# Rows of the weight blocks and of x by feature 5 KB apart in memory in place of 4 KB

### What does this kernel compute?

```python
h = rms_norm(x, g_mix)
q_a, k_a, v_a, z_a, q_b, k_b, v_b, z_b, g_a, g_b = split(h @ w_in)   # w_in 2048 x 12288
y_a = moba_attention(q_a, k_a, v_a, rel_bias) * silu(z_a)           # 8 heads x 128
y_b = retention(q_b, k_b, v_b) * silu(z_b)                           # 8 heads x 128
merged = sigmoid(g_a) * (y_a @ w_a) + sigmoid(g_b) * (y_b @ w_b)
x = x + merged @ w_out
x = x + sigmoid(rms_norm(x, g_ple) @ w_ple_gate) * (p @ w_ple_proj)
out = rms_norm(x, g_final)
```

### What was edited?

Each row of a block is followed by 256 floats of zeros in memory, in the tensor of weight blocks and in that of x by feature, so the rows begin 5,120 bytes apart in place of 4,096. The load reads the first 1024 floats of each row, as before; the DMAs, their number, their bytes and their places in SBUF stay as they were. The tensors grow by a quarter.

```diff
+FREE_WORDS = 256
@@ SyncE's queue, the load of a block
                     if kind == "xT":
                         src = x_t[e[2]]
                     else:
                         src = w_stream[W_OF[(kind,) + e[2:]]]
                     semaphore, _ = landing(s)
-                    sp.dma_start(raw_of(s), src).then_inc(semaphore, 16)
+                    sp.dma_start(raw_of(s), src[:, 0:STEP]).then_inc(semaphore, 16)
@@ on the host
+def spaced(blocks):
+
+    return np.concatenate([blocks, np.zeros(blocks.shape[:2] + (FREE_WORDS,), np.float32)], axis=2)
+
@@ on the host, in kernel()
-        "w_stream": stream_blocks(given["w_in"][0], given["w_a"][0], given["w_b"][0], given["w_out"][0],
-                                  given["w_ple_gate"][0], given["w_ple_proj"][0]),
-        "x_t": np.ascontiguousarray(x.T.reshape(KT // 2, 2, P, S).transpose(0, 2, 1, 3).reshape(KT // 2, P, STEP)),
+        "w_stream": spaced(stream_blocks(given["w_in"][0], given["w_a"][0], given["w_b"][0], given["w_out"][0],
+                                         given["w_ple_gate"][0], given["w_ple_proj"][0])),
+        "x_t": spaced(x.T.reshape(KT // 2, 2, P, S).transpose(0, 2, 1, 3).reshape(KT // 2, P, STEP)),
```

### What did one profiled run look like?

How to read it: one execution, slowest core, us unless ns; L and a number is a source line. 1 busy time by engine, 2 the same in 40 slices (tenths; PEclk the granted TensorE clock), 3 DMA queues, 4 the chain that set the end, 5 groups by cost and what they waited for, 6 DMA issues and landing times.

```text
span 499.1 us, 7229 instructions; the slowest of 8 cores (497.0 to 499.1 us)
## 1 busy us (share of the span) xinstructions
PE 460.5 (92%) x3034; PEld 275.9 (55%) x3034; DVE 146.2 (29%) x231; ACT 147.2 (29%) x245; POOL 18.7 (4%) x19
## 2 busy tenths in 40 slices
PE   1999999999999997999999979999998999998764
PEld 0857572663556554766665628888887333332222
DVE  2546505933331245342221471000100111020012
ACT  4544627413322152332221252423324000011013
POOL 5000000090000000000000000000000000000000
PEclk9999999999999998999999999999999999999998
DMA  8999999999999999999999999999999999999981
GB/s 232 343 331 324 318 338 327 329 327 337 326 317 344 327 326 331 324 339 323 337 315 336 325 332 328 330 334 313 340 331 337 317 342 327 322 336 341 321 299 61
DMA packets 44647, 159.59 MB, mean 320 GB/s; under 512 B 5268, under 2 KB 5526, under 8 KB 44616
## 3 DMA queue, kind: packets, MB, share of 16 engines
q1 hardware_dynamic: 44456, 158.86, 97.0%
q10 hardware_dynamic: 160, 0.28, 0.1%
HBM read 158.58 MB, written 0.54 MB: 319 GB/s over the span
## 4 chain that ended last, share of the span: by engine, by line
PE 76%; DMA 12%; DVE 6%; ACT 3%; issue 2%; SPq 0%; DVEq 0%; ACTq 0%
PE bank L818 28%; PE bank L808 12%; PE bank L809 11%; DMA raw<-in_w_stream 11%; PE bank L810 11%; PE bank L944 6%; PE bank L888 2%; PE bank L978 2%; DMA cols_sb<-in_cols 1%; ACT k_swap L1219 1%; DVE slot L1319 1%; PE bank L951 1%; DVE slot L1313 1%; ACT slot L1126 1%; PE bank L1015 1%
## 5 line engine op out<-in xcount | busy, mean ns | idle before, releaser
L818 PE MATMUL bank<-raw,h 128*64 128x512 f32 x256 | 118.8, 603 | 0.8 <-ACT t_ga L1173 0.8
L819 PE MATMUL bank<-raw,h 128*64 128x512 f32 x256 | 118.8, 603 | 0.0
L818 PEld LDWEIGHTS bank<-raw,h 128*64 128x64 f32 x256 | 32.4, 138 | 60.5 <-issue 58.8
L808 PE MATMUL bank<-slot,slot 128*128 128x512 f32 x128 | 52.4, 409 | 13.0 <-DVE slot L1319 13.0
L809 PE MATMUL bank<-slot,slot 128*128 128x512 f32 x128 | 50.5, 395 | 0.0
L1313 DVE SCALAR_TENSOR_TENSOR slot<-raw,cols_sb,slot 128x512 fp32r<-128x512 f32 x48 | 34.8, 767 | 53.1 <-ACT slot L1121 53.1
L810 PE MATMUL bank<-slot,slot 128*128 128x512 f32 x128 | 50.3, 393 | 0.0
L1319 DVE TENSOR_TENSOR slot<-raw,slot 128x1024 fp32r<-128x1024 f32 x24 | 30.7, 1279 | 60.2 <-ACT slot L1126 59.7
L1121 ACT ACTIVATE slot<-raw,cols_sb 128x512 fp32r<-128x512 f32 x48 | 32.0, 715 | 53.0 <-PE bank L810 46.9
L818 PE MATMUL bank<-raw,x_f 128*64 128x256 f32 (+1 forms) x96 | 33.2, 463 | 10.7 <-DMA raw<-in_w_stream 10.5
L808 PEld LDWEIGHTS bank<-slot,slot 128*128 128x128 f32 x128 | 24.4, 191 | 29.2 <-issue 22.8
(11 more groups left out here) (166 smaller groups left out, 601.6 us busy)
## 6 DMA issues: line engine op xcount, KB each, us to landing
raw<-in_w_stream SPq DMA_DIRECT2D x292, 512.0 KB, 19.0
raw<-in_x_t SPq DMA_DIRECT2D x8, 512.0 KB, 15.0
x_row<-in_x_tok SPq DMA_DIRECT2D x1, 512.0 KB, 6.5
turn_sb<-in_c_turn SPq DMA_DIRECT2D x2, 128.0 KB, 16.0
table<-bias_row SPq DMA_DIRECT2D x8, 32.0 KB, 12.3
out<-ple SPq DMA_DIRECT2D x1, 256.0 KB, 2.4
out<-ple ACTq DMA_DIRECT2D x1, 256.0 KB, 2.9
onehot<-in_c_onehot SPq DMA_DIRECT2D x1, 66.0 KB
```

What stands on the lines that cost most here:

```text
L808: pe.matmul(acc, st_hi, mv_hi, start=first, stop=False)
L818: pe.matmul(acc[0:OWN, :], st, left, start=first, stop=last)
L819: return pe.matmul(acc[OWN:P, :], st, right, start=first, stop=last)
```

### How fast was the old version?

| what | value |
|---|---|
| time, median of 3 runs | 497.54 us |
| span of the profiled execution, slowest core | 499.1 us |
| spans of the 8 cores | 497.0 to 499.1 us |
| TensorE busy | 460.5 us, 92% |
| VectorE busy, ScalarE busy | 146.2 us, 147.2 us |
| memory read by the core | 158.58 MB |
| load of weight blocks: number, size, median from issue to landing | 292, 512 KB, 19.0 us |
| mean granted TensorE clock, die 0 and die 1 | 0.993 and 0.996 |

### What was predicted before the run?

The prediction took the DMA stream to bound the kernel, 159.59 MB at 329 GB/s taking 485 us, with TensorE close behind. With no work added or removed and the rate within half a per cent, it forecast 497.3 us, range 489.5 to 502.

### What happened to the run time?

Slower: a run takes 0.77% more time than it did.

The changed kernel takes 501.33 us (median of 6 runs, 500.76 to 502.42) against 497.56 us before (6 runs, 497.28 to 498.49): a ratio of 1.0077, 95% interval 1.0065 to 1.0088. It is slower by 3.8 us.

What follows compares the result with a forecast made beforehand.

Steps and rivals of the forecast that it cites:

- The DMA stream bounds the kernel, and a slower one shows in full: Whole stream: 16 DMA engines fully busy from 25 us at 328 to 329 GB/s; slower loading delays every later block.
- Nothing is added or removed; only how memory serves the rows can change: Block loads: bytes, DMAs, 4 KB rows and slots stay; only the memory's rate can alter, one per cent being 4.8 us.
- The rate stays within half a per cent, and so no change: 497.3 us: Stream of blocks: rate taken as nearly unchanged, so 497.3 us; within 0.2% was given a chance of 0.35.
- A contiguous block should already be easy to serve, and skipping one KB in five could lose a little: Reading a block's rows: gaps could lose a little rate; slower by over 0.2% was given 0.29.
- The rival, that rows farther apart would spread the requests and bring 490 us: Engines reading together hit different memory parts: stream 2% faster, 490 us; faster by over 0.2% was given 0.36.
- The range, 489.5 to 502 us: Whole kernel's time: range around the predicted 497.3 us, with about 487 us reckoned as the floor.

### Why was the prediction wrong?

The main cause of the slowdown of 3.8 us is the gap between the rows of one block. With the same free memory put behind each block, so that the rows were contiguous again, the kernel ran at the pace of before (497.4 against 497.7 us, mean spans); with the gap in the weight blocks alone it took 501.7 us. Gaps of 0.25, 1 and 4 KB cost 0.2, 3.6 to 4.0, and 18.2 us. With the gap of 1 KB most of the cost is a tail, in which a few of the 16 DMA engines still work after the others have finished: the last block landed 5.3 us later where only about 1 us worth of bytes was missing at 470 us.

Point by point:

- *The DMA stream bounds the kernel, and a slower one shows in full.* Right. When the last landing came 5.3 us later, the spans were 5.2 us longer (means of four cores with contiguous rows and four with the gap in the weight blocks). Where TensorE was slower the gap cost less, as it should if the stream is then no longer the limit: on cores whose mean granted clock was 0.93 to 0.945 the spans were 514.7 us with the gap in the weight blocks (23 cores) and 513.8 us before (40 cores), 0.9 us in place of 4.0.
- *Nothing is added or removed; only how memory serves the rows can change.* Right: the same 44,647 packets and 159.59 MB.
- *The rate stays within half a per cent, and so no change: 497.3 us.* This is the step that failed. Its first half held, and the "and so" didn't: it reckoned the time from the mean rate alone. The mean rate was 329 GB/s with and without the gap over 425 us. But each load arrives in 16 parts, and the kernel uses a block only when the last of the 16 is in. With the gap in the weight blocks these arrivals spread over 9.8 to 12.5 us late in the stream, with contiguous rows measured beside it over 5.5 to 6.2 us, at the same mean rate. At 470 us the stream with the gap was behind by about 1 us worth of bytes, and its last landing was 5.3 us late: most of the cost was in how the work lay among the engines and little in the sum of it. The mean spreads of the runs go roughly with the cost for gaps of 0 to 1 KB (5.4 to 7.2 us with contiguous rows, 6.5 us with 0.25 KB, 8.9 to 11.3 us with 1 KB), though single cores overlap (up to 9.5 us with contiguous rows, from 7.1 us with 1 KB). The spread was never changed alone, so that it carries the cost is read from the traces and not shown by an experiment. With a gap of 4 KB it does not carry it: there the rate itself fell, by 3 to 5% up to 470 us, and the spread was no larger (6.8 to 11.7 us).
- *A contiguous block should already be easy to serve, and skipping one KB in five could lose a little.* This was the right direction, held too lightly: slower was given 0.29, under the chance of a gain. It was a guess at the rate, and what was lost was mostly not rate. The rival, that rows farther apart would spread the requests and bring 490 us, found no support in any run.
- *The range, 489.5 to 502 us,* held the time, near its upper end. It was drawn for changes of rate, so that it also covers the tail is luck.

The Trainium skill, in "DMA: Bandwidth & Descriptors", section "Latency and other measured facts", advises for row pitches (the distance from one row's start to the next) at large powers of two to pad by a few KiB or to lay tiles out contiguously. These blocks were contiguous already, their rows were only 4 KB apart, and no run here has rows at such large distances. The measurements agree with the second half of that advice: padding contiguous rows by 1 KB each cost 0.77%.

What stays open is why the gap makes some of the 16 engines late, and why a gap of 4 KB lowers the rate instead. The traces do not tell which engine moved a packet, so whether it is the same engine in every block is not known. The cause isn't the distance of the blocks, nor rows lying across multiples of 4 KB (contiguous rows shifted by 1, 2 or 3 KB: 494.8 against 495.0 us), nor the same addresses falling to the same engine in every block (with each block moved on by one row the kernel was still 2.9 us over before, of 3.6). Between the skipped bytes themselves and where steps of 5 KB put the rows in memory, in units larger than 4 KB, no run decides.

### What carries over to other kernels?

Where a stream of loads sets the pace, look at two numbers and not one: the mean GB/s, and how far apart the arrivals of one load are. A DMA share well under 1 while blocks are still to land shows the second: here it was 0.07 in the last 5 us before the last block with the gap. Keep the rows of a block that is read as a whole contiguous in memory, and if free space is wanted put it behind the block. And before two profiles are compared for an effect under 1%, hold each one's span against the timed runs: here the profiled execution of before was 3.5 us slower than the runs it stood for. The spread of the arrivals and the bytes moved by a fixed time can still be compared, with care: they told a lower rate (153.5 against 154.2 MB by 470 us) from a longer tail.

### What did the runs show of the hardware that was not expected?

- Skipped bytes cost more than in proportion: 0.25 KB per 4 KB row 0.2 us (within its error), 1 KB 3.6 to 4.0 us, 4 KB 18.2 us, over a stream of 300 blocks. The first two steps and the last are not one effect: with 1 KB most of the cost is the tail, with 4 KB it is the rate.
- With rows 8 KB apart the core read 219 GB/s in the first 25 us, 302 GB/s up to 100 us, and 330 GB/s from 200 us on, with the same distance of rows and the same sizes of load all the time. Something other than the distance of the rows alone sets that loss; what it is was not tried.
- The spread of the 16 arrivals grows along the stream with contiguous rows too: 1.6 us in the first 25 us and 5.8 us from 440 us on, on one core of the run with the free memory behind each block (medians).
- One kernel on one chip had mean spans of 497.7 us and 495.0 us in two sets of runs, with the cores at a granted clock of 0.975 or more in both. A difference between kernels that is under 3 us and not measured side by side says nothing.
